# Small products reordered around seven waits of TensorE, and unread products in four places

**Profile.** One profiled execution on the slowest core, in us unless ns is written; L12 is line 12 of the kernel. 1 busy time (PEld: TensorE's weight loads), 2 busy tenths in 40 slices (PEclk: granted clock), 3 DMA queues, 4 the chain that ended last, 5 costly groups with the idle time before them and its releaser, 6 DMA issues.

```text
span 1508.0 us, 26873 instructions
## 1 busy us (share of the span) xinstructions
PE 1431.7 (95%) x11343; PEld 1020.3 (68%) x11343; DVE 556.8 (37%) x1362; ACT 340.3 (23%) x782; POOL 124.9 (8%) x186
## 2 busy tenths in 40 slices
PE   7999999999899999999989999999699998999997
PEld 5887678876646667464368999998475676555554
DVE  1715415154444276173151111111356823333323
ACT  2322312224321232271140010000242313011010
POOL 0310100101410000220020000000200001000000
PEclk9999999999999999999999999999899999999999
DMA  9473944739966301677237999999592065999996
GB/s 301 143 245 102 293 136 128 224 112 295 288 192 201 111 28 48 206 233 273 89 153 284 347 394 393 400 400 410 188 377 83 19 223 186 379 397 392 390 400 269
DMA packets 174845, 367.02 MB, mean 243 GB/s; under 512 B 20797, under 2 KB 139320, under 8 KB 150048
## 3 DMA queue, kind: packets, MB, share of 16 engines
q1 hardware_dynamic: 157568, 323.30, 60.0%
q0 software_dynamic: 11216, 32.49, 6.7%
q10 hardware_dynamic: 5968, 9.92, 1.8%
HBM read 345.26 MB, written 20.40 MB: 242 GB/s over the span
## 4 chain that ended last, share of the span: by engine, by line
PE 83%; DVE 6%; DMA 6%; ACT 3%; issue 1%; POOL 0%; SPq 0%; ACTq 0%; DVEq 0%
PE ps_proj L685 29%; PE ps_proj L1360 8%; PE ps_score L1360 8%; PE ps_outp L1360 8%; PE ps_outp L685 8%; DMA ring<-in_exp_w 3%; PE ps_outp L1283 3%; DMA arena<-in_exp_w 2%; PE ps_outp L1456 2%; PE ps_proj L804 1%; PE ps_turn L831 1%; PE ps_turn L685 1%; PE ps_score L854 1%; PE ps_proj L1194 1%; PE ps_score L1283 1%
## 5 line engine op out<-in xcount | busy, mean ns | idle before, releaser
L685 PE MATMUL ps_proj<-h_t,ring 128*128 128x256 f32 (+1 forms) x1184 | 325.3, 432 | 8.8 <-DVE h_t L2454 4.0
L685 PEld LDWEIGHTS ps_proj<-h_t,ring 128*128 128x128 f32 x1184 | 225.2, 193 | 100.8 <-issue 72.0
L1360 PE MATMUL ps_score<-ring,arena 128*32 128x384 f32 (+2 forms) x1600 | 103.0, 383 | 2.9 <-DMA ring<-in_exp_w 2.8
L685 PE MATMUL ps_proj<-ring,h_t 128*128 128x256 f32 x448 | 100.1, 381 | 0.0
L1360 PEld LDWEIGHTS ps_score<-ring,arena 128*32 128x32 f32 (+1 forms) x1600 | 89.4, 113 | 15.7 <-issue 8.2
L1360 PE MATMUL ps_proj<-ring,arena 128*32 128x384 f32 (+2 forms) x1568 | 97.5, 380 | 1.5 <-DVE arena L2988 1.4
L1360 PEld LDWEIGHTS ps_proj<-ring,arena 128*32 128x32 f32 (+1 forms) x1568 | 89.6, 112 | 10.4 <-issue 2.3
L685 PEld LDWEIGHTS ps_proj<-ring,h_t 128*128 128x128 f32 x448 | 84.3, 190 | 14.1 <-issue 3.2
L1780 ACT ACTIVATE arena<-ps_proj 128x512 f32<-128x512 f32 (+3 forms) x62 | 34.9, 567 | 235.3 <-PE ps_proj L685 227.6
L1360 PE MATMUL ps_outp<-ring,arena 128*32 128x384 f32 (+2 forms) x1200 | 81.2, 423 | 1.3 <-DVE arena L3000 1.3
L1360 PEld LDWEIGHTS ps_outp<-ring,arena 128*32 128x32 f32 x1200 | 62.3, 110 | 14.9 <-DVE arena L3000 1.8
(11 more groups left out here) (417 smaller groups left out, 1960.4 us busy)
## 6 DMA issues: line engine op xcount, KB each, us to landing
ring<-in_exp_w SPq DMA_DIRECT2D x78, 1024.0 KB, 10.5
ring<-in_ada_w SPq DMA_DIRECT2D x48, 1024.0 KB, 6.5
ring<-in_output_blocks SPq DMA_DIRECT2D x42, 1024.0 KB, 10.8
ring<-in_w_in SPq DMA_DIRECT2D x30, 1024.0 KB, 6.8
arena<-in_exp_w SPq DMA_DIRECT2D x25, 1024.0 KB, 20.9
ring<-in_even_w_in SPq DMA_DIRECT2D x12, 1024.0 KB, 7.3
ring<-in_w_out SPq DMA_DIRECT2D x8, 1024.0 KB, 9.6
arena<-in_output_blocks SPq DMA_DIRECT2D x8, 1024.0 KB, 30.6
```

Of the source, the lines that this page charges most:

```text
L685: last = pe.matmul(out, w, a, start=(i == 0), stop=(i == len(pairs) - 1))
L1360: last = pe.matmul(b[p0:p0 + pn, c0:c0 + wn], x_of(p0, lo, pn), w(w0, wn), start=first and p0 not in strip[:i], stop=done and p0 not in st ...
```

**Old kernel.**

| | before |
|---|---|
| median of three runs | 1509.75 us (1509.52 to 1511.52) |
| profiled execution, its own time | 1509.61 us |
| its span | 1508.0 us |
| mean granted TensorE clock | 0.986 of full speed |
| TensorE busy with products | 1431.7 us (95%) |
| VectorE / ScalarE / GpSimd busy | 556.8 / 340.3 / 124.9 us |
| share of TensorE in the chain that ended last | 83% |
| share of VectorE / DMA / ScalarE in it | 6% / 6% / 3% |
| moved by DMA | 367.02 MB, mean 243 GB/s |

**Computes.**

```python
x = first_block(x, ...)           # 2 layers: latent attention, differential attention with a norm
                                  # of its output, top-k attention, short convolution; out projection
# second_block, layer 0: even_mixer (neighbourhood attention heads + two-way mLSTM heads)
h_m = rms_norm(h_f + h_bw) * sigmoid(mo)
out = concat([o_a, h_m]) @ w_out
# layer 1: odd_mixer (grouped-query attention on the latent tokens)
# each layer ends with the mixture:
scores = sigmoid(h @ router_w)    # best group of experts, top 2 in it, weights w
for e in range(16):
    y = y + comb[:, e:e+1] * ((silu(h @ w1[e]) * (h @ w3[e])) @ w2[e])
```

**Patch.** Nothing of what is computed changes. On TensorE: in a step of the first block's attention, the sums of the differential heads' norm go ahead of the `beside` products; three unread products stand behind the first norm; the eight small products that turn the mLSTM's rows into columns alternate with the products of the first output gate's chunk, in two banks; the heads' transposes are split in two and go between the first products of the even mixer's output; `at_work_beside` issues unread products behind the place products of both mixtures, and more unread ones stand behind the first mixture. On ScalarE: the norm's square root comes ahead of the step's other drain, followed by a load of the exponential's table; the columns are drained between the two chunks of the gate. On VectorE: the last convolution step moves from one attention step to a later one and now signals that the mixers' output is ready, and all four heads are scaled before the first is gated.

```diff
--- before.py
+++ after.py
@@ -838,10 +838,10 @@
                     if i >= 3 and i % 2 and pairs:
                         got("turn", turn_use[i - 2])
                         pairs(*[(units[j][2], turned_of[(base + j) % 4]) for j in (i - 3, i - 2)])
+                    if extra and i == extra[0]:
+                        extra[1]()
                     if i in beside:
                         beside[i]()
-                    if extra and i == extra[0]:
-                        extra[1]()
                 unit[0] += n
 
             def pair_of_scores(*terms):
@@ -863,6 +863,8 @@
                 pe.transpose(b[:, 0:12 * KC], ada_in[:, l, 0, :], ident[0:12 * KC, 0:12 * KC]).then_inc(filled["outp"], 1)
 
             norm(h1, S)(0, 4)
+            for _ in range(3):
+                pe.matmul(bank["score"][0][:, :], ident, const[:, 0:512], start=True, stop=True)
             for l in range(DEPTH):
                 feature_major(h1, S, ready=mixer_input())
 
@@ -1229,14 +1231,19 @@
             unit[0] += 2 * PAIRS
             mark["near_attention"] = use["outp"]
 
-            feature_major(h2, T2)
+            w = slot_view(weights(), KC, 256)
+            mo_bank, col_bank = claim("proj"), claim("proj")
             pe.wait_ge(scan_ready, 1)
-            b = claim("proj")
-            for t in range(4):
-                for q, r in enumerate((c_row, s_row)):
-                    lo = (2 * t + q) * 36
-                    last = pe.matmul(b[:, lo:lo + 36], r[:, t * P:(t + 1) * P], ident[0:36, 0:36], start=True, stop=True)
+            for k in range(KC):
+                last = pe.matmul(mo_bank[:, :], w[:, k, 0:P], h2[:, k, :], start=(k == 0), stop=(k == KC - 1))
+                if k == KC - 1:
+                    last.then_inc(filled["proj"], 1)
+                r = (c_row, s_row)[k % 2][:, k // 2 * P:(k // 2 + 1) * P]
+                last = pe.matmul(col_bank[:, 36 * k:36 * k + 36], r, ident[0:36, 0:36], start=True, stop=True)
             last.then_inc(filled["proj"], 1)
+            mo_bank = claim("proj")
+            chain(mo_bank[:, :], [(w[:, k, P:2 * P], h2[:, k, :]) for k in range(KC)]).then_inc(filled["proj"], 1)
+            done_with("proj")
             def products(h):
 
                 p0 = 64 * (h % 2)
@@ -1270,8 +1277,8 @@
                 for _ in range(BESIDE.get(i, 0)):
                     modulation()
 
-            def heads_turned():
-                for h in range(HEADS):
+            def heads_turned(lo, hi):
+                for h in range(lo, hi):
                     pe.wait_ge(hacc_scaled, h + 1)
                     b = claim("turn")
                     for t in range(4):
@@ -1292,7 +1299,10 @@
                 both_slots.append((f, slot_view(n % RING, KC, 256), [claim(f) for _ in range(2)]))
                 for c in range(2):
                     part(f, both_slots[i][2][c], both_slots[i][1], c, 0, 4)
-            heads_turned()
+                    if i == 0 and c == 1:
+                        heads_turned(0, 2)
+                    elif i == 1 and c == 0:
+                        heads_turned(2, HEADS)
             got("turn", use["turn"])
             mark["heads_turned"] = use["turn"]
             mark["x_even"] = [("outp", use["outp"]), ("score", use["score"]), ("outp", use["outp"] + 2), ("outp", use["outp"] + 4)]
@@ -1313,6 +1323,13 @@
 
                 got("score", use["score"])
                 b = bank["score"][use["score"] % 2]
+                for _ in range(count):
+                    pe.matmul(b[:, :], ident, const[:, 0:512], start=True, stop=True)
+
+            def at_work_beside(count):
+
+                pe.wait_ge(drained["outp"], use["outp"] - 1)
+                b = bank["outp"][use["outp"] % 2]
                 for _ in range(count):
                     pe.matmul(b[:, :], ident, const[:, 0:512], start=True, stop=True)
 
@@ -1537,6 +1554,7 @@
                 chosen = spread[:, 0:n // P, :].rearrange("p b e -> p (b e)")
                 chain(b[:, 0:ne], [(cst("before"), chosen)])
                 chain(b[:, ne:2 * ne], [(cst("ones"), chosen)]).then_inc(filled["score"], 1)
+                at_work_beside(5 if l == 0 else 4)
                 if l == 1:
                     last_experts()
                     return
@@ -1684,11 +1702,13 @@
                 mark["moe_done", 0] = use["turn"]
 
             experts(0)
-            at_work(6)
+            at_work(9)
             for i in range(3):
                 mixed_turned(i)
+                at_work((5, 2, 0)[i])
             norm(h2[:, :, S:T2], S)(0, 4)
             mixed_turned(3)
+            at_work(4)
             ready = mixer_input()
 
             def turn_pairs(c):
@@ -1917,14 +1937,15 @@
                 two = [(0, P), (P, 3 * P)]
                 for i in range(3 * HEADS):
                     softmax(two, 2 if i < HEADS else 1, -1.0)
+                    if i == 2 * HEADS - 1:
+                        evac(root[:, 0, :], ACT.Sqrt, scale=1.0 / 64, bias=EPS)
+                        warm_up(ACT.Exp)
                     if i in SIDE[l]:
                         side_out(SIDE[l][i])
                     if i == 2 * HEADS - 2:
                         act.wait_ge(drained["outp"], mark["heads", l] + HEADS // 2)
                         act.activation(o_sq.rearrange("p (a b) -> p a b", a=2), y1[:, 2:4, :], ACT.Square
                                        ).then_inc(o_sq_ready, 1)
-                    if i == 2 * HEADS - 1:
-                        evac(root[:, 0, :], ACT.Sqrt, scale=1.0 / 64, bias=EPS)
                 for i in range(3 * HEADS, 3 * HEADS + 2):
                     if i in SIDE[l]:
                         side_out(SIDE[l][i])
@@ -2052,13 +2073,13 @@
                                    ).then_inc(drained["proj"], 1)
             for _ in range(NEAR_MODS):
                 modulation_out()
-            for c in range(2):
-                evac(mo_t[:, c, :])
+            evac(mo_t[:, 0, :])
             b = take("proj")
             bv = b[:, 0:288].rearrange("p (t q r) -> p t q r", t=4, q=2)
             act.activation(col[:, :, 0, :], bv[:, :, 0, :], ACT.Copy)
             act.activation(col[:, :, 1, :], bv[:, :, 1, :], ACT.Exp, scale=-1.0).then_inc(drained["proj"], 1)
             act.wait_ge(drained["proj"], use["proj"])
+            evac(mo_t[:, 1, :])
             def products(h):
                 if h >= 2:
                     act.wait_ge(wgt_masked, 2 * h - 2)
@@ -2518,7 +2539,7 @@
                     else:
                         dve.wait_ge(drained["proj"], mark["d_b", l])
                         step(dve.tensor_tensor(conv_h, conv_h, conv_b, ALU.mult))
-                        dve.tensor_tensor(y1[:, 6:8, :], conv_h, gates[3], ALU.mult)
+                        dve.tensor_tensor(y1[:, 6:8, :], conv_h, gates[3], ALU.mult).then_inc(y_ready, 1)
                 two = [(0, P), (P, 3 * P)]
                 units = []
 
@@ -2549,19 +2570,19 @@
                         step(dve.scalar_tensor_tensor(out=yb, in0=yb, scalar=sub_g[:, l:l + 1], in1=rstd[:, :],
                                                       op0=ALU.mult, op1=ALU.mult))
                     else:
-                        dve.tensor_tensor(y1[:, 2:4, :], y1[:, 2:4, :], gates[1], ALU.mult).then_inc(y_ready, 1)
+                        dve.tensor_tensor(y1[:, 2:4, :], y1[:, 2:4, :], gates[1], ALU.mult)
 
                 def apart(part):
 
                     if part < 2:
                         conv(part)
+                    elif part == 8:
+                        conv(2)
                     elif part >= 4:
-                        if part == 7:
-                            conv(2)
                         subln(part - 4)
                 dve.wait_ge(bias1_ready, 1)
                 dve.wait_ge(barred_ready, l + 1)
-                attention(units, (range(HEADS, 3 * HEADS), apart), True)
+                attention(units, (range(HEADS, 3 * HEADS + 1), apart), True)
                 for c in range(0, KC, 2):
                     b = take("outp")
                     ins = dve.tensor_tensor(x_lat[:, c:c + 2, :], b[:, :].rearrange("p (a b) -> p a b", a=2),
@@ -2759,12 +2780,10 @@
             dve.wait_ge(hacc_root, 1)
             hi = head_inv[:, :, :].rearrange("p t h -> p (t h)")
             step(dve.reciprocal(hi, hi))
-            scaled(0)
-            scaled(1)
+            for h in range(HEADS):
+                scaled(h)
             for h in range(HEADS):
                 gated_head(h)
-                if h + 2 < HEADS:
-                    scaled(h + 2)
 
             def add_gated(b, c, l, j, streams):
```

**Predicted.** The prediction took TensorE, with 83% of the span in the chain of waits, to set the end wherever the change touches; its terms sum to 17 us, less 3 us taken off, giving 1496 us, range 1489 to 1504.

**Effect.** Run time went down by 0.7%.

The changed kernel takes 1498.8 us (median of four, 1498.3 to 1499.7) against 1509.6 us before (1509.2 to 1511.5): a ratio of 0.993, with a 95% interval of 0.9918 to 0.9943. The profiled execution's span fell from 1508.0 to 1498.0 us.

A forecast was written before the change was run, and what follows sets the result against it.

The forecast's parts named there:

- the heads' transposes: From 690 to 720 us, idle 2.45 us and clock 1.8 us; turning heads between products that don't wait saves 4 us.
- The six terms: Start 1.5, first block's attention 5.3, column products 3, heads 4, unread products beside routing 2.5, behind first mixture 0.7 us.
- The start: 48 products behind the first norm: three unread products fit into the wait and bring the full clock forward, 1.5 us.
- The first block's attention: Both layers' attention: table load, convolution step and half the first layer's lowered clock together save 5.3 us.
- the square root's table load: In the first block's attention: it leaves the softmax chain, where it costs about 1.3 us a layer.
- The convolution step: In the first block's attention: the last convolution step leaves the way of a softmax, 0.9 us a layer.
- The clock's part of the 5.3 us: In the first layer: the lowered clock, 0.06 of 30 us (1.8 us), goes in half of the cases.
- The column products: From 600 to 630 us, clock 0.89 costs 3.3 us; small products between long ones probably avoid most, 3 us.
- The unread products beside the routing: Both mixtures: they save half of the clock's 1.8 us (750-780 us) and 3.3 us (1260-1290 us), 2.5 us.
- Behind the first mixture: The place behind the first mixture, counted as 0.7 us saved, with no mechanism spelled out.
- The 3 us taken off: Subtracted for lowered clocks coming back elsewhere and for the last experts, where the busy weights' DMA sets the pace.
- The way named to the slower side: Unread products at half clock (0.86, not 0.43 us), TensorE late to mixtures' rows and transposes: some 1513 us; slower 0.03.

**Why the prediction was right, and where its sum was off.**

The main cause of the measured outcome (1498.8 us after 1509.6 us) is the heads' transposes, which no longer wait for VectorE: this stage went from 34.26 to 29.41 us, 4.85 of the 10.0 us by which the spans differ. In all seven kernels that had this part it took 29.41 or 29.42 us, and with this part alone the kernel took 1504.96 us against 1508.75 us beside it, a ratio of 0.9977 (0.9961 to 0.9993). The prediction (1496 us, 1489 to 1504) forecast 4 us here, from TensorE's idle time and its lowered clock; 2.9 us of waiting and 1.96 us of half clock went, so that this mechanism is the forecast's. Direction and range were right too. Of the other five terms only the start came out near its size. The six terms add up to 17 us, and the stages that they name gave 9.9 us. That the forecast is only 2.8 us off is in part luck: 3 us had been taken off for other reasons, and stages for which nothing was forecast (the way to the first top-k scores and the experts of both mixtures) were 1.8 us shorter, with a cause that stays open. Term by term:

- The start, where three unread products stand ahead of the first 48, forecast as 1.5 us: 1.8 us measured. With the three products left out the first stage took 27.3 instead of 25.1 us. They didn't fit into the wait whole, as the prediction had it: the 48 products began 0.49 us later than before and took 2.27 us less.
- The first block's attention, forecast as 5.3 us: 2.4 us. The step that failed is "the square root's table load leaves the softmax chain, where it costs about 1.3 us a layer". It left, and 0.16 us came of it: from the start of the 32 products ahead of that softmax to the products behind its weighted values 17.15 us passed before (140.78 to 157.93 us) and 16.99 us after (138.41 to 155.40 us). Before, VectorE's reciprocal for the norm (1.74 us) lay between the same two softmax steps, and VectorE idled only 0.34 us behind it until the exponential came, although ScalarE loaded the exponential's table in between (1.28 us from 153.46 us). VectorE's instructions before:

```profile
153.69 1.74 DVE L2547 RECIPROCAL rstd<-parts_root 128x256 f32<-128x256 f32 x1
155.78 0.17 DVE L2401 RECIPROCAL inv<-total 128x2 f32<-128x2 f32 x1 [0.34 <-ACT both_probs L1836]
```

After, the reciprocal ends last there, as this part of the chain shows:

```profile
149.51 0.91 PE ps_score L854 x8
...
151.55 1.67 DVE rstd L2568
...
153.44 0.56 DVE both_probs L2426 x2
```

- The convolution step, forecast within those 5.3 us as 0.9 us a layer, gave 0.97 us in the first layer and nothing in the second, where the same stretch took 0.6 us longer. There the output projection's weights land 7.3 us after TensorE has released their slot, and the chain after goes through that load:

```profile
354.84 1.04 PE ps_proj L804 x16
...
355.90 7.26 DMA ring<-in_w_out
...
363.41 2.61 PE ps_outp L685 x11
```

  The clock's part of the 5.3 us, put at 0.9 us, was 1.7 us: with the old order two of three traces had a lowered clock in the first layer, and with the new one none of five. With the first block's old order put back the kernel took 1500.9 us.

- The column products, forecast as 3 us ("now between long ones"): 0.0 us. The clock held, worth 3.4 us (in the kernel before it was 0.50 to 0.66 over 8 us), but the forecast left out what the interleaving costs: each pair of a long and a small product took 1.39 us where 1.11 us had done, 2.3 us for eight, and the new order of the banks brought two waits for drains of 0.6 us. With the old order put back the kernel took 1499.2 us, and the stage 59.84 us either way. With the interleaving left in, two of five traces had a lowered clock further on in this stage and took 63.05 us.
- The unread products beside the routing, forecast as 2.5 us: 1.1 us (0 in the first mixture, 1.2 in the second). The clock was full at both, where half of its loss had been forecast to go. What failed is that the term put the products' own time at nothing. Where the prediction prices one, for its slower outcome, it has 0.43 us at full clock, which is one of the two instructions that a product consists of; a whole one took 0.87 us, five 4.35 us. They stood 2.0 us longer in the chain than the wait that they were to fill (4.35 against 2.37 us in the first mixture). With two and one instead of five and four the kernel took 1495.9 us, and each mixture's stage was 1.7 us shorter (the intervals of the two kernels overlap); with none it took 1504.1 us. The products don't always hold the clock at the second mixture: with the column products put back in their old place it fell there in spite of four, and the stage took 74.3 us.
- Behind the first mixture, forecast as 0.7 us: 0.2 us lost. The 32 products that follow begin behind four unread ones, 3.44 us of the chain. With the heads alone changed, so without the added products here, the stage took 46.3 us with a lowered clock, against 44.4 us before and 44.6 us after; whether the added ones prevent that, two traces don't show.
- The 3 us taken off "for lowered clocks that come back elsewhere" was right in kind: one came near 404 us, at the second block's first 32 products, and cost 1.7 us. It isn't shown that the change brings it, since with two and one unread products beside the routing it was absent. The other reason for it, that the weights' DMA sets the pace of the last experts, was not borne out as a loss: loads of 30 to 32 us stand in the chain there before and after, but it was 9.2 us ahead when the first output product of these experts began and 10.0 us at the end.

The way named to the slower side, unread products at half clock that make TensorE late, did not happen: the clock was full at both mixtures' rows. Part of its mechanism was there: the unread products ended late, by 2.0 us, though at full clock.

**What to carry to other kernels.**

Give one engine's short products another place when the chain goes back and forth between two engines: the 4.85 us that no longer waiting brought came out alike in seven kernels, whatever the rest did. Count what is put into a wait by the trace's duration of the whole product and keep it shorter than the wait, and look for the second thing that ends almost as late as the one that is removed. A lowered clock that is avoided is worth what its place costs, here 1.7 to 3.4 us, less the work that avoids it; compare stage by stage over several traces, because another one can come or go in the same execution.

**What the runs showed of the hardware.**

The lowered clock came in some executions and not in others at the same place of the same code. Each kernel has one trace. In the first layer's attention with its old order two of three traces had it (6.67 us for a stretch that takes 4.99 us at full clock); two of the three, one with it and one without, are of programs that differ only from the heads' transposes on. Near 404 us five of all eight traces had it. In eleven runs of the kernel before, the mean granted clock lay between 0.982 and 0.990. The Trainium skill, in TensorE: Matmul & The Clock Gate (section Part 1, on the HAM clock gate), states that the number of slow products at a kernel's start varies between runs of one kernel; these traces agree (12.63 and 12.01 us for the first 48 products of the two programs just named), and show it in the middle of a kernel too.

It also fell with TensorE busy in the whole stretch. In the kernel before TensorE was busy for 2.00 of every 2 us from 600 to 630 us, and after eight small products (1.90 us) the clock lay between 0.50 and 0.66 for about 8 us (622 to 630 us). With long products between the small ones it read 1.00 behind them.

At the start the granted clock reads 1.00, yet in the kernel before the first norm's 16 instructions of sums took 2.92 us, where the same 16 took 1.52 us at 1089 us. So the recorded clock doesn't tell how fast the engine's first products run.

A load of ScalarE's table took 1.28 us at each place. The Trainium skill, in ScalarE activation tables: per-element evaluation and per-set limits (section "What a function is on this engine"), gives 1283 ns, and the trace agrees.
